# The context's falling MLP product by seven block products, and four modulation steps moved to the next layer's heads

### Which function is being tuned?

```python
def squared_relu_mlp(h, w1, w2):              # w1: 1024 x 4096 (rising), w2: 4096 x 1024 (falling)
    return jnp.square(jax.nn.relu(h @ w1)) @ w2
...
mod_x = (s_x @ w_mod[l] + b_mod[l])[:, None, :]   # w_mod[l]: 1024 x 6144, one vector for each stream
mod_c = s_c @ w_mod[l] + b_mod[l]
...
x = x + g2_x * rms_norm(f_x, norm_g[l, 3])
if not last:
    f_c = squared_relu_mlp(modulate(rms_norm(ctx, norm_g[l, 2]), sh2_c, sc2_c), w_mlp_in[l], w_mlp_out[l])
    ctx = ctx + g2_c * rms_norm(f_c, norm_g[l, 3])
```

### Which lines change?

The context's falling product now uses the latents' seven products, in one pass over all 4096 rows instead of two halves of the columns: the four blocks of the tokens are its two token tiles by two row blocks, so all seven results (seven of eight PSUM banks) are held until the pass ends. VectorE makes the eight sums of each of the 16 pairs, one pair ahead; the sums for the next rising product (`token_sums`) are spread between the pairs. Steps (1, 7) to (1, 10) of the modulation move from beside the four first slabs of this product to slabs 0 and 1 of the context's heads and slabs 2 and 3 of the latents' heads in layer 1. The diff, cut to its core:

```diff
-SIDE_STEPS = {**{s: [(1, s)] for s in range(7)}, **{s: [(1, s - 1)] for s in range(8, 12)}, 16: [(1, 11)],
-              **{17 + s: [(2, 2 * s), (2, 2 * s + 1)] for s in range(6)}}
-SIDE_AT = {"L0c": 0, "L0x": 16}
+SIDE_STEPS = {**{s: [(1, s)] for s in range(7)}, 16: [(1, 11)], **{17 + s: [(2, 2 * s), (2, 2 * s + 1)] for s in range(6)},
+              32: [(1, 7)], 33: [(1, 8)], 42: [(1, 9)], 43: [(1, 10)]}
+SIDE_AT = {"L0c": 0, "L0x": 16, "L1c heads": 32, "L1x heads": 40}
...
@@ def dve_token_sums(dve, k, tag):
         dve.tensor_tensor(out, a, b, ALU.subtract).then_inc(*dve.done("token_sums", tag, i))
         dve.wait_ge(*k.ev("token_sums", tag, i))
+        yield i
...
@@ pe_heads, after_slab(n)
+        pe_side(pe, k, stage + " heads", n)
@@ dve_heads, mod_step(r)
+        dve_side(dve, k, stage_name(hd.layer, stream) + " heads", r)
...
@@ class Fall:
-        first, second = (slice(t * P, (t + 1) * P) for t in self.tiles())
+        first, second = (slice(t * P, (t + 1) * P) for t in fall_tiles(tag, self.v))
...
-        at = 16384 if g % 2 == (tag == "L0x") else 18432
+        at = (10240 if context else 16384) + 2048 * (g % 2 != (tag == "L0x"))
...
+def fall_tiles(tag, v):
+    return (0, 1) if tag == "L0c" else (v, v + 2)
+
+def fall_passes(tag):
+    return 1 if tag == "L0c" else 2
+
+def fall_out(k, tag):
+    return k.carve(8192, TT_C, D) if tag == "L0c" else k.y
...
 def pe_split_down(pe, k, tag):
-    for g in range(2 * FALL_PAIRS):
+    for g in range(fall_passes(tag) * FALL_PAIRS):
...
+def dve_context_down(dve, k):
+
+    token_sums = dve_token_sums(dve, k, "L0x")
+    for g in range(1, FALL_PAIRS - 1):
+        dve_fall_sums(dve, k, "L0c", g + 1)
+        if g % 2:
+            next(token_sums, None)
+    dve_weight_sums(dve, k, "L0x", 0)
+    dve_fallen(dve, k, "L0c", 0)
+    for t in range(TT_C):
+        dve_fall_gated(dve, k, "L0c", ("L0c", "g2"), t)
+    for t in range(TT_C):
+        dve_fall_added(dve, k, "L0c", t)
...
@@ def tensor_program(pe, k):
     pe_mlp_up(pe, k, "L0c", T_C)
     pe_modulated(pe, k, ("L0x", 2), y2, TT_X)
-    pe_mlp_down(pe, k, "L0c", TT_C)
+    pe_split_down(pe, k, "L0c")
     pe_rows(pe, k, ("L0x", "g2"), k.cols(("L0x", "g2"), 8))
...
@@ def scalar_program(act, k):
-    act_residual(act, k, ("L0c", "down"), TT_C, none)
+    act_split_down(act, k, "L0c", None)
...
@@ def vector_program(dve, k):
     dve_mlp(dve, k, "L0c", T_C)
+    dve_fall_sums(dve, k, "L0c", 0)
     dve_scale_cols(dve, k, ("L0x", 2), k.mods[:, 0], 0, 0, 32, g0[2])
     dve_modulated(dve, k, ("L0x", 2), TT_X, k.cols(("L0x", 2), 8), k.mods[:, 0, 24:32, 0], k.hT, [k.ev("columns", ("L0x", 2))])
-    dve_token_sums(dve, k, "L0x")
-    dve_mlp_down(dve, k, "L0c", TT_C, k.cx, none, y2)
+    dve_fall_sums(dve, k, "L0c", 1)
+    dve_context_down(dve, k)
     copy_row(dve, k, ("L0x", "g2"), 1, [k.ev("gated", ("L0c", "down"), 1, TT_C - 1)])
...
@@ def gpsimd_program(pool, k):
-    pool_residual(pool, k, ("L0c", "down"), TT_C, none)
+    pool_split_down(pool, k, "L0c", None)
```

More of the change, by code:

```diff
@@ L439, in side_sums @@
         return k.mod_sums[:, :]
-    return k.junk[:, SLAB_N:] if (m, n) in ((1, 11), *((2, i) for i in range(MOD_SLABS))) else k.y[:, 3, 0:SLAB_N]
+    return k.junk[:, SLAB_N:] if m == 2 or n >= 7 else k.y[:, 3, 0:SLAB_N]
 def sp_side(sp, k, tag, slab):
@@ L750, in __init__ @@
     def __init__(self, k, tag):
-        self.k, self.stage, self.uT = k, (tag, "up"), first_uT(k)
+        self.k, self.stage, self.uT = k, (tag, "up"), first_uT(k, tag)
         self.T2, self.T3, self.T4 = (k.y[:, i, :].rearrange("p (c t) -> p c t", t=HALF) for i in range(3))
@@ L2990, in __init__ @@
         self.v, q = divmod(g, FALL_PAIRS)
+        context = tag == "L0c"
         self.ks, c = divmod(q, HC)
@@ L2993, in __init__ @@
         row = self.ks * DC + c
-        uT, slabs = first_uT(k), [k.slab(key) for key in self.keys]
-        first, second = (slice(t * P, (t + 1) * P) for t in self.tiles())
+        uT, slabs = first_uT(k, tag), [k.slab(key) for key in self.keys]
+        first, second = (slice(t * P, (t + 1) * P) for t in fall_tiles(tag, self.v))
         self.A11, self.A12, self.A21, self.A22 = (uT[:, j, n] for n in (first, second) for j in (row, row + HC))
         self.B11, self.B12, self.B21, self.B22 = (slab[:, j, :] for j in (c, c + HC) for slab in slabs)
-        at = 16384 if g % 2 == (tag == "L0x") else 18432
+        at = (10240 if context else 16384) + 2048 * (g % 2 != (tag == "L0x"))
         self.S1, self.S2, self.S3, self.S4 = (k.carve(at + 1536, 4, P)[:, i, :] for i in range(4))
@@ L3001, in __init__ @@
         self.rows, self.last = (row, row + HC), c == HC - 1
-    def tiles(self):
-        return self.v, self.v + 2
     def factors(self, i):
@@ L3008, in factors @@
                 (self.S1, self.B12), (self.S2, self.T2), (self.S3, self.T3))[i - 1]
+def fall_tiles(tag, v):
[4 more added lines that the diff above has]
+    return k.carve(8192, TT_C, D) if tag == "L0c" else k.y
 def sp_split_down(sp, k, layer, tag):
-    for v in range(2):
+    for v in range(fall_passes(tag)):
         for ks in range(FF // (DC * P)):
@@ L3046, in dve_fall_sums @@
         dve.wait_ge(*k.ev("fall_step", tag, g - 2))
-    elif g == (tag == "L1x"):
+    elif tag != "L0c" and g == (tag == "L1x"):
         dve.wait_ge(*k.ev("split", tag, UNITS - 1, 4))
@@ L3066, in act_fall_out @@
 def act_fall_out(act, k, tag, v):
-    for i, t, r in ((1, v, 0), (5, v + 2, 1)):
+    m, (first, second) = fall_out(k, tag), fall_tiles(tag, v)
+    for i, t, r in ((1, first, 0), (5, second, 1)):
         act.wait_ge(*k.ev("fall", tag, v, i))
-        act.activation(k.y[:, t, half(r)], k.bank(((tag, "down"), v, i)), ACT.Copy).then_inc(*act.done("fall_out", tag, v, i))
+        act.activation(m[:, t, half(r)], k.bank(((tag, "down"), v, i)), ACT.Copy).then_inc(*act.done("fall_out", tag, v, i))
         k.ev.same(("freed", ((tag, "down"), v, i)), "fall_out", tag, v, i)
@@ L3082, in added @@
         k.ev.same(("freed", ((tag, "down"), v, i)), "fallen", tag, v, i)
-    first, fourth, third = k.y[:, v, half(0)], k.y[:, v, half(1)], k.y[:, v + 2, half(0)]
+    m, tiles = fall_out(k, tag), fall_tiles(tag, v)
+    first, fourth, third = m[:, tiles[0], half(0)], m[:, tiles[0], half(1)], m[:, tiles[1], half(0)]
     added(6, k.mod_sums[:, :], first, k.ev("fall_out", tag, v, 1))
@@ L3092, in pool_fallen @@
 def pool_fallen(pool, k, tag, v):
-    fifth = k.y[:, v + 2, half(1)]
+    m, (first, second) = fall_out(k, tag), fall_tiles(tag, v)
+    fifth = m[:, second, half(1)]
     pool.wait_ge(*k.ev("fallen", tag, v, 6))
     pool.wait_ge(*k.ev("fall_out", tag, v, 5))
-    pool.tensor_tensor(k.y[:, v, half(1)], k.mod_sums[:, :], fifth, ALU.add).then_inc(*pool.done("fall_fourth", tag, v))
+    pool.tensor_tensor(m[:, first, half(1)], k.mod_sums[:, :], fifth, ALU.add).then_inc(*pool.done("fall_fourth", tag, v))
     pool.wait_ge(*k.ev("fall_fourth", tag, v))
     pool.wait_ge(*k.ev("fallen", tag, v, 7))
-    pool.tensor_tensor(fifth, k.y[:, v + 2, half(0)], fifth, ALU.add).then_inc(*pool.done("fall_last", tag, v))
+    pool.tensor_tensor(fifth, m[:, second, half(0)], fifth, ALU.add).then_inc(*pool.done("fall_last", tag, v))
 def fallen_halves(k, tag, v):
-    return ((v, 0, k.ev("fallen", tag, v, 2)), (v, 1, k.ev("fallen", tag, v, 3)),
-            (v + 2, 1, k.ev("fall_last", tag, v)), (v + 2, 0, k.ev("fallen", tag, v, 4)))
+    first, second = fall_tiles(tag, v)
+    return ((first, 0, k.ev("fallen", tag, v, 2)), (first, 1, k.ev("fallen", tag, v, 3)),
+            (second, 1, k.ev("fall_last", tag, v)), (second, 0, k.ev("fallen", tag, v, 4)))
 def act_split_down(act, k, tag, key):
@@ L3111, in act_split_down @@
     added = added_to(stage)
-    for v in range(2):
+    for v in range(fall_passes(tag)):
         act_fall_out(act, k, tag, v)
         for t, r, event in fallen_halves(k, tag, v):
-            act_half_square(act, k, stage, t, r, k.y[:, t, half(r)], event)
+            act_half_square(act, k, stage, t, r, fall_out(k, tag)[:, t, half(r)], event)
+        if key is None:
+            continue
         for t in (v, v + 2):
@@ L3129, in dve_fall_gated @@
         dve.wait_ge(*k.ev("row", gate, r))
-    dve.tensor_tensor(k.y[:, t, :], k.y[:, t, :], k.gate_row[:, :], ALU.mult).then_inc(*dve.done("gated", stage, 1, t))
+    rows = fall_out(k, tag)[:, t, :]
+    dve.tensor_tensor(rows, rows, k.gate_row[:, :], ALU.mult).then_inc(*dve.done("gated", stage, 1, t))
 def dve_fall_added(dve, k, tag, t):
-    stage = (tag, "down")
+    stage, x = (tag, "down"), k.cx if tag == "L0c" else k.x
     dve.wait_ge(*k.ev("inv_rms", (stage, t)))
@@ L3137, in dve_fall_added @@
     for h in range(2):
-        dve.scalar_tensor_tensor(k.x[:, t, half(h)], k.y[:, t, half(h)], k.cols(("rms", (stage, t)), 1),
-                                 k.x[:, t, half(h)], ALU.mult, ALU.add).then_inc(*dve.done("added", stage, t, h))
```

(22 more changed lines are left out.)

### What does the profiler show before the change?

How to read it: one execution, slowest core, us unless ns; L and a number is a source line. 1 busy time by engine, 2 the same in 40 slices (tenths; PEclk the granted TensorE clock), 3 DMA queues, 4 the chain that set the end, 5 groups by cost and what they waited for, 6 DMA issues and landing times.

```text
span 3477.5 us, 40775 instructions
## 1 busy us (share of the span) xinstructions
PE 3234.9 (93%) x16668; PEld 2012.6 (58%) x16668; DVE 1523.6 (44%) x3491; ACT 679.5 (20%) x1616; POOL 214.6 (6%) x259
## 2 busy tenths in 40 slices
PE   7997979999999999789999989997899999999997
PEld 3544656846874455566884445453456656556655
DVE  1325774765765621674335631587332222121211
ACT  2203642101220011452220020261110000000001
POOL 1100000000110020000110010032000000000000
PEclk9998999999999999899999999999899999999999
DMA  8422003663653432012223422102289999999997
GB/s 340 170 116 73 1 1 121 263 245 121 248 212 151 175 131 80 37 38 73 73 97 145 193 80 80 43 1 101 103 348 427 427 427 427 427 427 427 427 427 308
DMA packets 51978, 696.42 MB, mean 200 GB/s; under 512 B 6319, under 2 KB 6858, under 8 KB 9872
## 3 DMA queue, kind: packets, MB, share of 16 engines
q1 hardware_dynamic: 49264, 686.69, 48.4%
q0 software_dynamic: 2528, 7.13, 0.7%
HBM read 691.70 MB, written 2.10 MB: 200 GB/s over the span
## 4 chain that ended last, share of the span: by engine, by line
PE 77%; DMA 9%; DVE 9%; issue 2%; ACT 2%; POOL 1%; SPq 0%; DVEq 0%; POOLq 0%; ACTq 0%
PE psum L132 73%; PE psum L135 4%; DMA slab<-in_w_up 4%; DVE stats L154 2%; ACT region L138 1%; DVE region L141 1%; DMA region<-in_w_up 1%; DMA hT<-in_w_up 1%; DMA region<-in_w_down 1%; DMA slab<-in_w_mod 1%; DMA slab<-in_w_down 1%; DMA slab<-in_w_gate 1%; DMA hT<-in_w_gate 1%; DVE region L151 1%; DVE psum L141 1%
## 5 line engine op out<-in xcount | busy, mean ns | idle before, releaser
L132 PE MATMUL psum<-slab,region 128*64 128x256 f32 (+1 forms) x3232 | 656.7, 437 | 32.9 <-DMA slab<-in_w_down 14.2
L132 PE MATMUL psum<-region 64*128 64x256 f32 (+7 forms) x2916 | 549.4, 420 | 67.1 <-ACT region L138 50.5
L132 PE MATMUL psum<-slab,hT 128*128 128x512 f32 (+2 forms) x1408 | 558.5, 553 | 1.4 <-DVE hT L148 1.4
L132 PEld LDWEIGHTS psum<-slab,region 128*64 128x64 f32 (+1 forms) x3232 | 330.7, 151 | 320.6 <-issue 211.1
L132 PEld LDWEIGHTS psum<-region 64*128 64x128 f32 (+3 forms) x2916 | 318.1, 170 | 254.3 <-issue 134.3
L138 ACT ACTIVATE region<-psum 128x256 f32<-128x256 f32 (+2 forms) x408 | 151.2, 394 | 1524.6 <-PE psum L132 1205.4
L132 PE MATMUL psum<-hT,slab 128*128 128x256 f32 (+1 forms) x1444 | 421.3, 448 | 7.3 <-DVE hT L141 6.9
L132 PEld LDWEIGHTS psum<-slab,hT 128*128 128x128 f32 x1408 | 262.5, 193 | 269.4 <-issue 264.5
L132 PEld LDWEIGHTS psum<-hT,slab 128*128 128x128 f32 x1444 | 273.5, 192 | 132.2 <-issue 94.9
L135 PE MATMUL psum<-ident,region 128*128 128x128 f32 x1176 | 186.5, 292 | 26.9 <-DVE region L151 11.5
L135 PEld LDWEIGHTS psum<-ident,region 128*128 128x128 f32 x1176 | 137.5, 149 | 116.0 <-issue 79.9
(11 more groups left out here) (252 smaller groups left out, 3102.6 us busy)
## 6 DMA issues: line engine op xcount, KB each, us to landing
slab<-in_w_mlp_out SPq DMA_DIRECT2D x40, 2048.0 KB, 8.4
slab<-in_w_gate SPq DMA_DIRECT2D x38, 2048.0 KB, 29.2
slab<-in_w_down SPq DMA_DIRECT2D x37, 2048.0 KB, 28.4
slab<-in_w_up SPq DMA_DIRECT2D x35, 2048.0 KB, 27.0
slab<-in_w_mod SPq DMA_DIRECT2D x24, 2048.0 KB, 10.4
slab<-in_w_mlp_in SPq DMA_DIRECT2D x24, 2048.0 KB, 9.4
slab<-in_w_in SPq DMA_DIRECT2D x21, 2048.0 KB, 8.3
region<-in_w_up SPq DMA_DIRECT2D x20, 2048.0 KB, 24.5
```

The costliest lines, as they stand in the source:

```text
L132: return self.real.matmul(out, lhsT, rhs, start=start, stop=stop) if self.real else Dry()
```

### How long did it take before?

| | |
|---|---|
| median of 3 runs | 3478.27 us (3477.84 to 3479.45) |
| the profiled execution's own time, and its span | 3479.26 us, 3477.5 us |
| TensorE busy in the span | 3234.9 us (93%) |
| VectorE busy | 1523.6 us (44%) |
| ScalarE busy | 679.5 us (20%) |
| GpSimd busy | 214.6 us (6%) |
| share of TensorE in the chain that ended last | 77% |
| share of VectorE in it | 9% |
| mean granted TensorE clock | 0.973 of full |
| `L0c down` | 697.04 to 814.2 us of the span |
| `L0x up` | from 814.93 us |
| `L0x down` | 1030.78 to 1223.1 us |
| heads of layer 1 | from 1223.12 us |

### What was expected?

The prediction took TensorE to set the pace in the context's falling product, its matmuls running without a gap. Its terms, -13.7 + 1.9 + 3.9 = -7.9 us, gave 3470.3 us, range 3465.5 to 3476.

### What happened to the run time?

Change in run time: -0.25%.

The changed kernel takes 3469.61 us (median of nine runs, 3468.64 to 3470.79) against 3477.97 us before (nine runs, 3475.09 to 3480.86): ratio 0.9975, 95% interval 0.9965 to 0.9985, some 8.4 us less; the interval reaches from 5.2 to 12.2 us. The profiled execution has a span of 3467.7 us; TensorE is busy 3219.6 us in it, VectorE 1578.1 us, ScalarE 679.5 us, GpSimd 218.5 us. The mean granted clock is 0.973, as before.

The account below looks back on a forecast made before the run.

Parts of the forecast that it names:

- Sixteen products of 0.86 us: In the context's falling product, 112 block products instead of 128 on TensorE were to save 13.7 us.
- The moved steps, counted as zero: Four modulation steps, 1.70 us of TensorE each, leave the context's fall and return in layer 1's heads: zero net.
- The strongest way to the other side: Each moved step holds VectorE while TensorE waits, about 4 us each, giving 3486 us; chance of slower 0.07.
- The start: Before the context's fall TensorE waits for VectorE's eight sums, partly hidden: 1.5 us first pair, 0.4 second, later pairs none.
- The length of the eight sums: VectorE's sums for a pair: four of 512 columns at 0.68 us, four of a quarter of that, some 3.7 us.
- The end: After the context's fall VectorE is free at 9.3 us, not 5.4; the next rise's 3.36 us stall grows some 3.9.
- The sum: Whole kernel: -13.7 + 1.9 + 3.9 = -7.9 us, so 3470.3 us; chance of faster 0.58.

### Why was the prediction right, and where it was off?

**The main cause.** The kernel is 8.4 us faster because TensorE, which sets the pace in the context's falling product, does 112 block products there instead of 128. Sixteen products of 0.86 us are 13.7 us; some 5 us of them are given back at the two ends of the stage, 1.2 us at its start and 3.7 us in a longer stall of the next stage. In the traces the stage shrank from 117.01 to 96.21 us, which is the 13.7 us and the 7.1 us of the four modulation steps that went elsewhere: with the plain product kept and only those steps moved it took 109.87 us.

**The moved steps, counted as zero.** This held. With the plain product kept and the four steps moved alone the kernel took 0.9996 of the time before (0.9988 to 1.0005): the context's fall lost 7.1 us and the heads of layer 1 gained 5.8 (four steps of 1.71 us, less some 1.1 us by which one tile of the heads ran at a higher clock). The strongest way to the other side, that TensorE would wait some 4 us for VectorE at each moved step, did not come about: no moved step shows a wait, and the tightest one had its sums 2.5 us early.

**The start, put at 1.5 us for the first pair and 0.4 us for the second.** This is the term that was mis-sized: 1.9 us were forecast, and some 1.2 us were lost. The first product came 1.47 us later, of which 0.27 us was there already when the transposes ahead of it began (693.78 against 693.51). For the second pair no wait showed, 0.0 us: VectorE had its sums at 703.73, and TensorE asked at 704.60. The path was in part another one, too. The prediction had TensorE wait for the first pair's sums, partly hidden behind the transposes; it said that they stand ahead of VectorE's modulation of the latents, but put no wait on that. In the trace the sums end at 697.43, hidden altogether, and the wait of 1.04 us is for VectorE's copies of the latents' modulated rows out of PSUM, which stand behind the sums and began 3.3 us later than before (697.55 against 694.26).

The length of the eight sums came out near by luck. The prediction's own terms, four of 0.68 us and four of a quarter of that, add up to 3.4 us and not to the 3.7 it gives, and a sum of 128 columns is not a quarter: it is 0.28 us long in the trace. The eight took 3.3 us all the same, since the records overlap: the next sum starts 0.60 us after the start of one of 512 columns and 0.20 us after one of 128. The Trainium skill, "VectorE: DVE Perf Modes", section on the TRN2 errata, gives (N + 151)/0.96 ns for a float32 addition of two tensors with N columns. As an estimate from that formula 512 columns are 0.69 us, 128 are 0.29 us and 1024 are 1.22 us, and the trace has 0.69, 0.28 and 1.22: the lengths agree. For a chain of sums the measurement decides: eight such lengths would be 3.9 us, and they took 3.3.

**The end, put at 3.9 us of longer stall.** Measured 3.68 us (7.04 against 3.36). VectorE came to the next stage's weight sums 9.09 us after the last product, where the prediction had 9.3 us, read from the end of the latents' falling product, and 5.4 us was the time before. That this lateness and the modulation step behind it (11 us of VectorE's sums at the start of the latents' rising product) together make the stall was shown by moving that step to the heads of layer 1 as well: the stall vanished with the plain product (3473.61 us) and with the seven products (3460.12 us, 0.9947 of the time before). In the traces of these two the seven products were 12.15 us ahead at the end of the rising product, and 7.62 us with the step in its old place.

**The sum.** The prediction had -7.9 us and 3470.3 us. With the terms as measured it is -13.7 + 1.2 + 3.7 = -8.8 us; the medians have -8.4 us and 3469.61 us. The interval of the measured change is 5.2 to 12.2 us less, so an agreement within half a microsecond is luck; it is the traces that bear the terms out.

### What carries over to other kernels?

Where an engine is busy without gaps, leaving out instructions was worth their full time inside the stage here (13.7 us for 16 products); what is given back stands at the two ends, where another engine has to prepare the first operands and to finish the last results, so work those two out and not an average. Work moved from one gapless stretch of an engine to another showed no gain by itself here (ratio 0.9996). For each step it took 11 us of VectorE's work out of the stage; whether the seven products needed that room was not tried. A stall that comes right behind a stage has to be read as the sum of all that the late engine has in front of it: here 3.7 us more of finishing work cost TensorE no wait once 11 us of side work no longer followed it.

### What did the runs show of the hardware?

The clock of TensorE after a short wait is not a fixed price. The windows of three kernels over the same products after the stall in the rise (us of the window; busy time of each engine with its count of instructions; then the granted clock, the share of the DMA engines, and GB/s), first the kernel after, then before, then the plain product with only the four modulation steps moved:

```profile
818.30:823.50 5.20, 5.16 (x16) 4.33 (x17) 3.73 (x7) 2.79 (x5) 1.05 (x2) 0.67 0.01 3
```

```profile
834.00:839.20 5.20, 5.20 (x16) 4.30 (x17) 3.77 (x7) 2.80 (x5) 1.01 (x2) 0.67 0.00 0
```

```profile
827.60:832.80 5.20, 5.20 (x24) 4.61 (x25) 3.78 (x8) 2.79 (x5) 1.00 (x2) 1.00 0.00 0
```

After waits of 7.04 and 3.36 us the granted clock was 0.67 over these 5.2 us, by which two thirds of them would be at 1.2 GHz and the rest at 2.4; after a wait of the same 3.36 us, in the third kernel, it was 1.00, and 24 records ran where the other two ran 16. At the start of the latents' fall the wait is 2.73 or 2.74 us in all five kernels, and that fall took 192.34 us before and with the seven products and step (1, 11) moved too, 194.04 us after, 194.03 us with the plain product and the four steps moved, and 195.4 us with the plain product and step (1, 11) moved too, with no change in its instructions. The granted clock of its first 8 us was 1.00, 1.00, 0.79, 0.79 and 0.61 in that order; over the 184 us behind these it was 1.00 in all five. The Trainium skill, "TensorE: Matmul & The Clock Gate", Part 1, says that the number of slow matmuls at the start differs between runs of the same kernel; these traces, of five kernels that are alike at this place, show the like in the middle of one. So a microsecond or two at such a place in a single pair of traces is not to be put down to a change: from before to after, the lead of 15.68 us at the start of the latents' fall was 13.98 us at its end, and that loss is of this kind.
